# The merge's first band moved into the samples' part of a hybrid decoder layer, with the samples' DMA order, store buffers and semaphore clears changed

### What is the reference?

```python
def layer(x, norm_gain, w_in, conv_w, w_up_conv, w_up_attn, w_out, conv_prev, attend):
    B, T = x.shape[0], x.shape[1]
    xn = rmsnorm(x, norm_gain)
    h = jnp.einsum('btd,dn->btn', xn, w_in)
    cb, cc, cu, cz, q, k, v, az, iq, ik, iw, gc, ga = split_cols(h)
    conv_y, conv_state = short_conv(cc * cu, conv_prev, conv_w)
    y_conv = cb * conv_y * jax.nn.silu(cz)
    ...
    y_attn = attend(q, k, v, iq, iw, ik) * jax.nn.silu(az)
    m = (jax.nn.sigmoid(gc) * jnp.einsum('btc,cd->btd', y_conv, w_up_conv)
         + jax.nn.sigmoid(ga) * jnp.einsum('bta,ad->btd', y_attn, w_up_attn))
    x = x + jnp.einsum('btd,de->bte', m, w_out)
    return x, k, v, ik, conv_state
```

### What was edited?

- One buffer `shared` of the whole program's lifetime holds the prompt's probabilities, then half of the samples' index keys and the first held gather, then the first band of the merge.
- The first band's loads, its SiLU gates, its convolution and its gated products are issued within the samples' part; the merge starts with the up-projections of that band. Its up-projection weight and attention loads wait for the weighing of pair 1.
- The replicas of pairs 2 and 3 are issued before the gathers of pair 2's keys and pair 1's values.
- From step 32 on, the projections' results are held in four buffers instead of two, in space that is free once the selection bias is done.
- One of the 27 weight loads of the prompt part moves from tile 12 to tile 15, so that the counts of the last five tiles read 2, 3, 3, 3, 1 instead of 3, 3, 3, 2, 1.
- The first square root stands before the second tile's square, after a first root on zeros.
- At the end, runs of consecutive semaphores are cleared by one instruction each.

```diff
-        for s in self.sems:
-            self.nc.gpsimd.sem_clear(s)
+        numbers = sorted(s.num for s in self.sems)
+        first = numbers[0]
+        for n, after in zip(numbers, numbers[1:] + [None]):
+            if after != n + 1:
+                self.nc.gpsimd.sem_clear(range(first, n + 1))
+                first = after
...
-REST_LOADS = [0, 0, 1, 1, 1, 1, 1, 2, 2, 2, 2, 2, 3, 3, 3, 2, 1]
+REST_LOADS = [0, 0, 1, 1, 1, 1, 1, 2, 2, 2, 2, 2, 2, 3, 3, 3, 1]
...
+            act.wait_ge(zeroed, 1)
+            o.done(nc.scalar.activation(junk[:, 0:4 * LEAD], zeros[:], ACT.Sqrt))
+            square(0)
+            root(0)
+            for k in range(1, N + 4):
                 if at(k):
                     square(k)
-                if at(k - 1):
+                if k > 1 and at(k - 1):
                     root(k - 1)
...
+FOUR_HELD = 32
...
-        w_rest, rest, hits = c.w_rest, c.rest, c.hits[0:ST]
+        big = m.sb("big", [P, 2 * KEYS])
+        w_rest, hits = c.w_rest, c.hits[0:ST]
+        rest = c.early[:, 2 * D:2 * D + 4 * CHUNKS[0][1]].rearrange("p (s t) -> p s t", s=4)
...
-        kidx = big[:, 0:DB * TPR * ID].rearrange("p (b n) -> p b n", b=DB)
+        kidx = [x.rearrange("p (b n) -> p b n", b=PAIRS) for x in (big[:, 0:PAIRS * TPR * ID], c.shared[:])]
...
-            big[:, 2 * KEYS:], xnT[:, 0:2 * TPR * P], xnT[:, 2 * TPR * P:4 * TPR * P])]
+            c.shared[:], xnT[:, 0:2 * TPR * P], xnT[:, 2 * TPR * P:4 * TPR * P])]
...
+        band = c.first_band = Named()
+        wide_band, parts = 4 * MB, c.shared[:]
+        band.c, band.u = (parts[:, n * (wide_band + 4 * LEAD):(n + 1) * (wide_band + 4 * LEAD)].rearrange(
+            "p (k t) -> p k t", k=4) for n in range(2))
+        at = 2 * (wide_band + 4 * LEAD)
+        band.b, band.z = (parts[:, at + n * wide_band:at + (n + 1) * wide_band].rearrange("p (k t) -> p k t", k=4)
+                          for n in range(2))
+        at += 2 * wide_band
+        band.gate = parts[:, at:at + KC * MB].rearrange("p (k t) -> p k t", k=KC)
+        at += KC * MB
+        band.taps = parts[:, at:at + 12].rearrange("p (j g) -> p j g", j=3)
+        at += 12
+        band.gain, band.part = parts[:, at:at + D], parts[:, at + D:at + D + 512]
+        band.attention, band.az = (c.early[:, 4 * D + n * wide_band:4 * D + (n + 1) * wide_band].rearrange(
+            "p (k t) -> p k t", k=4) for n in range(2))
+        band.conv_in, band.gate_in, band.az_acted, band.z_acted, band.gated, band.convolved = [m.sem(f"band_{n}") for n in (
+            "conv_in", "gate_in", "az_acted", "z_acted", "gated", "convolved")]
...
+        buffers = [i % 2 if i < FOUR_HELD else i % 4 for i in range(len(steps))]
+        stores = [buffers[:i].count(buffers[i]) for i in range(len(steps))]
...
-                sp.dma_start(rest_out[g][n][:, LEAD + t0:LEAD + t0 + width], rest[:, i % 2, 0:width]
-                             ).then_inc(rest_stored[i % 2], 16)
+                sp.dma_start(rest_out[g][n][:, LEAD + t0:LEAD + t0 + width], rest[:, buffers[i], 0:width]
+                             ).then_inc(rest_stored[buffers[i]], 16)
...
             sp.wait_ge(biased, 1)
+            sp.wait_ge(weighted, 2 * (NC + 1))
...
+            sp.wait_ge(k_turned, 2 * NC * PAIRS)
+            for dst, group in ((band.c, R_C), (band.u, R_U)):
+                sp.dma_start(dst, rest_out[group].rearrange("n p t -> p n t")[:, :, 0:LEAD + MB]).then_inc(band.conv_in, 16)
+            for dst, group in ((band.b, R_B), (band.z, R_Z)):
+                sp.dma_start(dst, rest_out[group].rearrange("n p t -> p n t")[:, :, LEAD:LEAD + MB]).then_inc(band.conv_in, 16)
+            for j in range(3):
+                sp.dma_start(band.taps[:, j, :], a["conv_w"][0, j, :].rearrange("(g p) -> p g", p=P),
+                             allow_slow_non_contiguous=True).then_inc(band.conv_in, 16)
+            for n in range(2):
+                sp.dma_start(band.gate[:, 4 * n:4 * n + 4, :], rest_out[R_GA + n].rearrange("n p t -> p n t")[:, :, LEAD:LEAD + MB]
+                             ).then_inc(band.gate_in, 16)
...
-            pool.wait_ge(rest_done, len(steps))
-            keys(2)
-            values(1)
+            pool.wait_ge(w_loaded[(len(loads) - 1) % 2], 16 * ((len(loads) - 1) // 2))
             pool.wait_ge(added, 1)
             replicate(2)
             pool.wait_ge(added, 2)
             replicate(3)
+            pool.wait_ge(rest_done, len(steps))
+            keys(2)
+            values(1)
...
-                    if i >= 2:
-                        act.wait_ge(rest_stored[i % 2], 16 * (i // 2))
-                    nc.scalar.activation(rest[:, i % 2, 0:width], ps_r[:, i % 2, 0:width], ACT.Copy).then_inc(rest_kept, 1)
+                    if i == FOUR_HELD:
+                        act.wait_ge(biased, 1)
+                    if stores[i]:
+                        act.wait_ge(rest_stored[buffers[i]], 16 * stores[i])
+                    nc.scalar.activation(rest[:, buffers[i], 0:width], ps_r[:, i % 2, 0:width], ACT.Copy).then_inc(rest_kept, 1)
...
+            act.wait_ge(*c.first_bands)
+            nc.scalar.activation(band.az, band.az, ACT.Silu).then_inc(band.az_acted, 1)
+            act.wait_ge(band.conv_in, 16 * 7)
+            nc.scalar.activation(band.z, band.z, ACT.Silu).then_inc(band.z_acted, 1)
             keep_att(2)
             keep_att(3)
...
+            dve.wait_ge(band.conv_in, 16 * 7)
+            v.done(nc.vector.tensor_tensor(band.c, band.c, band.u, ALU.mult))
+            for j in range(3):
+                for g in range(4):
+                    dst, tap = band.u[:, g, 0:MB], band.c[:, g, j:j + MB]
+                    if j == 0:
+                        v.done(nc.vector.tensor_scalar(dst, tap, band.taps[:, j, g:g + 1], None, ALU.mult))
+                    else:
+                        v.done(nc.vector.scalar_tensor_tensor(dst, tap, band.taps[:, j, g:g + 1], dst, ALU.mult, ALU.add))
+            v.done(nc.vector.tensor_tensor(band.u[:, :, 0:MB], band.b, band.u[:, :, 0:MB], ALU.mult))
             normalise(3)
+            dve.wait_ge(band.az_acted, 1)
+            nc.vector.tensor_tensor(band.attention, band.attention, band.az, ALU.mult).then_inc(band.gated, 1)
+            dve.wait_ge(band.z_acted, 1)
+            nc.vector.tensor_tensor(band.z, band.z, band.u[:, :, 0:MB], ALU.mult).then_inc(band.convolved, 1)
...
-            load_gate_a(0)
-            load_conv(0)
-            for j in range(3):
-                sp.dma_start(convw[:, j, :], a["conv_w"][0, j, :].rearrange("(g p) -> p g", p=P),
-                             allow_slow_non_contiguous=True).then_inc(taps_in, 16)
             sp.dma_start(up_c[:], a["w_up_conv"].rearrange("l (k p) n -> (l p) k n", p=P)).then_inc(up_c_in, 16)
             load_gate_c(0)
             load_attention(1)
...
-            act.wait_ge(*c.first_bands)
-            gate_attention(0)
             gates(0)
             gate_attention(1)
...
-            dve.wait_ge(*c.first_bands)
-            gate(0)
-            convolve(0)
-            close(0)
             merge_a(0)
             gate(1)
             merge_c(0)
...
+        shared = ctx.enter_context(nc.sbuf_tensor("shared", [P, 2 * TPR * P], F32))
...
-            c.prob = of_prompt("prob", [P, 2, NKV, S])
+            c.prob = c.shared[:].rearrange("p (s v t) -> p s v t", s=2, v=NKV)
```

More of the change, by code:

```diff
@@ L329, in keep_keys @@
                 nc.scalar.activation(ik_to, ps_kt[:, t % 2, 1, 0:rows(t)], ACT.Copy).then_inc(k_kept, 1)
-            for k in range(N + 4):
+            act.wait_ge(zeroed, 1)
[3 more added lines that the diff above has]
+            for k in range(1, N + 4):
                 if at(k):
                     square(k)
-                if at(k - 1):
+                if k > 1 and at(k - 1):
                     root(k - 1)
@@ L1079, in stage_sample_attention @@
         counts = m.sb("counts", [ST, Best.STEPS + 1])
-        big = m.sb("big", [P, 2 * KEYS + 2 * TPR * P])
-        w_rest, rest, hits = c.w_rest, c.rest, c.hits[0:ST]
+        big = m.sb("big", [P, 2 * KEYS])
+        w_rest, hits = c.w_rest, c.hits[0:ST]
+        rest = c.early[:, 2 * D:2 * D + 4 * CHUNKS[0][1]].rearrange("p (s t) -> p s t", s=4)
         masks = c.work.rearrange("p (a n) -> p a n", a=2)
@@ L1119, in stage_sample_attention @@
         first_in = m.sem("first_in")
-        rest_stored = [m.sem(f"rest_stored{s}") for s in range(2)]
+        rest_stored = [m.sem(f"rest_stored{s}") for s in range(4)]
         k_in = [m.sem(f"k_in{p}") for p in range(PAIRS)]
@@ L1148, in _ @@
                 sp.wait_ge(rest_kept, i + 1)
-                sp.dma_start(rest_out[g][n][:, LEAD + t0:LEAD + t0 + width], rest[:, i % 2, 0:width]
-                             ).then_inc(rest_stored[i % 2], 16)
+                sp.dma_start(rest_out[g][n][:, LEAD + t0:LEAD + t0 + width], rest[:, buffers[i], 0:width]
+                             ).then_inc(rest_stored[buffers[i]], 16)
```

(61 more changed lines are left out.)

### What does the profiler show before the change?

How to read it: one execution, slowest core, us unless ns; L and a number is a source line. 1 busy time by engine, 2 the same in 40 slices (tenths; PEclk the granted TensorE clock), 3 DMA queues, 4 the chain that set the end, 5 groups by cost and what they waited for, 6 DMA issues and landing times.

```text
span 2760.2 us, 31087 instructions
## 1 busy us (share of the span) xinstructions
PE 2594.2 (94%) x11618; PEld 1455.7 (53%) x11618; DVE 1849.1 (67%) x3866; ACT 830.2 (30%) x1365; POOL 49.2 (2%) x66
## 2 busy tenths in 40 slices
PE   7999999999999999999999988999999689999997
PEld 5644444454545545454545544545555456676663
DVE  4317889987788989878889898239991114453532
ACT  4222233322233233323332423422021442322220
POOL 0000000000000000000000000011000200000000
PEclk9999999999999999999999999999999889999998
DMA  7211111111111111110101010033134949443325
GB/s 212 58 24 50 45 44 41 36 47 40 35 43 35 50 36 37 31 48 27 42 27 45 24 34 25 25 146 151 54 109 116 276 184 310 154 159 107 134 35 27
DMA packets 212150, 215.30 MB, mean 78 GB/s; under 512 B 76192, under 2 KB 198688, under 8 KB 208352
## 3 DMA queue, kind: packets, MB, share of 16 engines
q1 hardware_dynamic: 204384, 153.13, 19.5%
q0 software_dynamic: 7072, 60.18, 7.0%
q10 hardware_dynamic: 544, 0.00, 0.0%
HBM read 157.56 MB, written 55.72 MB: 77 GB/s over the span
## 4 chain that ended last, share of the span: by engine, by line
PE 76%; DVE 14%; ACT 3%; issue 3%; DMA 2%; another core or an unknown queue 1%; SPq 0%; DVEq 0%; POOL 0%; ACTq 0%; POOLq 0%
PE attn_ps_r L942 24%; PE samp_ps_r L1253 9%; PE merge_ps_y L1820 8%; PE merge_ps_u L1805 8%; DVE early L121 5%; PE attn_ps_p L942 4%; DVE early L855 4%; PE attn_ps_o L1001 4%; PE attn_ps_p L987 3%; PE attn_ps_s L970 3%; PE norm_ps_kv L441 3%; PE attn_ps_s L1019 2%; PE norm_ps_t L472 2%; ACT prob L830 1%; PE samp_ps_t L1310 1%
## 5 line engine op out<-in xcount | busy, mean ns | idle before, releaser
L942 PE MATMUL attn_ps_r<-xnT,early 128*128 128x424 f32 (+2 forms) x2096 | 813.9, 533 | 8.7 <-ACT early L771 5.2
L121 DVE TENSOR_SCALAR_CACHE_REDUCE early<-early 128x384 uint8<-128x384 f32 (+13 forms) x448 | 661.3, 1476 | 13.0
L942 PEld LDWEIGHTS attn_ps_r<-xnT,early 128*128 128x128 f32 x2096 | 380.6, 190 | 323.2 <-issue 321.8
L1253 PE MATMUL samp_ps_r<-xnT,early 128*128 128x424 f32 (+1 forms) x720 | 258.3, 521 | 5.1 <-ACT early L1415 3.4
L790 ACT ACTIVATE attn_relu<-attn_ps_p 128x512 f32<-128x512 f32 (+1 forms) x288 | 151.4, 571 | 311.3 <-PE attn_ps_p L987 311.3
L1820 PE MATMUL merge_ps_y<-merge_w_out,merge_merged 128*128 128x512 f32 (+1 forms) x544 | 234.9, 592 | 0.0
L1253 PEld LDWEIGHTS samp_ps_r<-xnT,early 128*128 128x128 f32 x720 | 137.1, 191 | 124.1 <-issue 117.8
L855 DVE SCALAR_TENSOR_TENSOR early<-attn_relu,early 128x512 f32<-128x512 f32 (+3 forms) x266 | 182.1, 685 | 30.1 <-ACT attn_relu L807 3.0
L942 PE MATMUL attn_ps_p<-xnT,early 128*128 128x424 f32 (+2 forms) x448 | 197.2, 570 | 4.4 <-ACT early L771 3.6
L771 ACT ACTIVATE early<-attn_ps_r 128x424 f32<-128x424 f32 (+1 forms) x119 | 62.2, 523 | 423.7 <-PE attn_ps_r L942 423.2
L970 PE MATMUL attn_ps_s<-kT,qT 64*128 64x512 f32 (+3 forms) x640 | 150.4, 572 | 26.3 <-DVE early L890 20.6
(11 more groups left out here) (239 smaller groups left out, 2382.7 us busy)
## 6 DMA issues: line engine op xcount, KB each, us to landing
rest_t<-early SPq DMA_DIRECT2D x144, 212.0 KB, 1.9
early<-in_w_in SPq DMA_DIRECT2D x102, 256.0 KB, 3.4
early<-in_x_prompt SPq DMA_DIRECT2D x16, 512.0 KB, 3.8
merge_x<-in_x_prompt SPq DMA_DIRECT2D x8, 1024.0 KB, 5.0
out_y_prompt<-merge_y POOLq DMA_DIRECT2D x16, 512.0 KB, 4.2
rest_t<-early SPq DMA_DIRECT2D x36, 208.0 KB, 2.1
merge_ga<-rest_t SPq DMA_DIRECT2D x7, 1024.0 KB, 10.8
merge_gc<-rest_t SPq DMA_DIRECT2D x7, 1024.0 KB, 9.3
```

The costliest lines, as they stand in the source:

```text
L121: self.v.done(self.nc.vector.tensor_scalar(self.hits, self.x, limit, None, ALU.is_ge, ALU.add, accum_out=self.counts[:, n:n + 1]))
L942: ins = nc.tensor.matmul(bank_of(plan.items0[T] + at)[:, 0:width], w_rest[:, n % 2, k, :], c.xnT[:, k, t0:t0 + width], start=(k == 0), sto ...
L1253: ins = nc.tensor.matmul(ps_r[:, i % 2, 0:width], w_rest[:, (slot0 + j) % 2, k, :], c.xnT[:, k, t0:t0 + width], start=(k == 0), stop=(k == ...
```

### How fast was the old version?

| what | value |
|---|---|
| median of 3 runs | 2759.74 us (2757.91 to 2762.31) |
| the profiled execution | 2762.03 us, span 2760.2 us |
| PE busy | 2594.2 us (94%) |
| DVE busy | 1849.1 us (67%) |
| ACT busy | 830.2 us (30%) |
| mean granted TensorE clock | 0.984 |
| share of the ending chain on PE | 76% |

### What was predicted before the run?

The prediction took TensorE to set the end where the change acts. Its terms, 22 + 3 + 9 + 7 = 41 us and about 5 us from the clock, made 46 us, for 2713 us, range 2700 to 2730.

### Faster or slower?

Run time went down by 2.3%.

| | median | range | runs |
|---|---|---|---|
| before | 2760.9 us | 2757.91 to 2762.31 | 4 |
| changed | 2697.22 us | 2692.6 to 2698.31 | 4 |

The ratio is 0.9768, with a 95% interval of 0.9751 to 0.9784: 63.7 us faster.

A forecast was written before the change was run, and what follows sets the result against it.

The forecast's parts named there:

- the move of one weight load between the prompt's tiles: In the prompt part: moving one weight load between tiles is worth nothing sure, so it adds nothing to the sum.
- the clears: At the span's end: one clear of a range replacing some 140 single ones should save about 7 us, an estimate.
- the projections' buffers: In the last projections: four store buffers instead of two during the replica burst remove TensorE's 3.4 us wait, counted as 3.
- the merge's first band: At the merge's start: preparing it inside the samples' part removes 10.9 us of waits, less about 2 us, counted as 9.
- way to a slower kernel: Late convolution loads delay the last pair's normalising, and the moved load opens prompt idle time: about 2768 us; slower 0.03.
- The gathers: In the samples' attention: replicas sent earlier and other loads held back remove 27.4 us of key waits but about 5.
- The clock: On TensorE: less idling keeps its clock at 2.4 GHz, worth about 5 us more.
- the 2 us feared: Before the last two copies of the attention result: two SiLUs now stand there and cost about 2 us.
- The convolution, feared to hold up the last pair: In the samples' part: its loads arrive late, so VectorE's convolution delays the last pair's normalising; part of the 2768 us case.
- The early root: At the kernel's first norm: it saves nothing, since that norm waits for the second tile's mean anyway.

### Why was the prediction wrong?

The direction was right, and every term that the prediction counted was found with its sign. It failed at a term that it set to zero: it called the move of one weight load between the prompt's tiles worth nothing sure. That move gains 12 to 13 us. With the old placing put back into the changed kernel the time was 2709.2 us instead of 2697.2, and the new placing alone made the kernel before 13.2 us faster (2747.6 us). Those 12 to 13 us are most of the 17.7 us by which the forecast gain of 46 us fell short of the measured 63.7. Without them the kernel lies inside the range of 2700 to 2730 us. The rest, some 5 us, lies in terms that were sized too small: the clears, the projections' buffers and the merge's first band.

**The moved load.** Five projections make up one weight load; they take TensorE 28 us, worked out from 113.65 us for 20, and VectorE doesn't wait for them. In tile 12 TensorE sets the pace: with the load there, in the changed kernel with the old placing, it was busy 143.6 of 146 us and VectorE 120.1. Without the load tile 12 became 13.1 us shorter and tile 13 another 6.1. In tile 15 VectorE sets the pace: it was busy 142.0 of 149 us and TensorE 129.4. The load that came in filled time in which TensorE had waited for VectorE, and tile 15 became only 1.3 us longer, tile 16 2.6. The scores' wait for VectorE's softmax step, 15.6 us before between 1480 and 1800 us, is gone after. The load had hidden some waits in tile 12 as well: between 1000 and 1300 us the scores' wait for VectorE rose from 1.4 to 4.9 us, so that its leaving gained 19 us there and not 28. The prediction had no row on the prompt's tiles at all; it looked only where the large waits were and took a placing of equal total work for neutral. Its way to a slower kernel, that the move opens idle time in the prompt part, has the sign the wrong way round.

**The gathers.** Sending the replicas first and holding other loads back was said to save 22 us of waits for keys. In the traces the stretch from the end of the projections to the end of the samples' attention is 25.1 us shorter, a better clock included. The 19.9 us for the last pair's keys came mainly from the order of issue on GpSimd: with the replicas put behind the gathers again a wait of 16.1 us came back and the time rose by 13.5 us. The 7.5 us for pair 2's keys came mainly from 3 MB of loads of another queue: with the hold on them taken away that wait was 6.4 us instead of 1.4, and the time rose by 5.5 us. The Trainium skill, "DMA: Bandwidth & Descriptors", section "Issuing engines are not separate DMA queues", says that transfers started by different engines run on the same DMA engines and interleave; the trace agrees, with 6.4 against 1.4 us of wait when loads issued by SyncE stand beside gathers issued by GpSimd. Of the 27.4 us of waits for keys the prediction left about 5 us standing; 1.4 us stayed, and some 2.5 us of waits for ScalarE's copies of the keys appeared in their place.

**The clock.** The prediction expected about 5 us from less idling, spread over the stretch. The granted clock rose from 0.86 to 0.97 of 2.4 GHz between 2150 and 2200 us. Before, 16 transposes took 3.77 us right after each of TensorE's two waits for keys, and 2.04 us (twice 1.02) when it had been running. An estimate from the chains: right behind the arrival of the keys, transposes and scores took 4.1 us longer than the same work further on, and in the changed kernel 1.9 us longer, so that the clock gave back about 2 us here. Together with 2.4 us in the merge, told below, that is near the 5 us expected, but no run measured it apart.

**The projections' buffers.** Four buffers instead of two were said to be worth about 3 us, by TensorE's own wait of 3.4 us. The last 20 projections became 5.4 us shorter, 119.05 to 113.65 us. With two buffers put back beside the replicas' traffic TensorE waited 4.5 us and the time rose by 6.6 us; so this term was somewhat too small.

**The first band.** Preparing the merge's first band early was said to be worth 9 us; 12.8 us were gained between the end of the samples' attention and the first output projection, by the two traces alone. Of this, 10.9 us of waits became 1.1 us. The 192 matmuls ahead of the first output projection took 43.36 us in one piece, where before 64 took 15.58 us and 128 took 30.18 us, 45.76 us together. These 2.4 us go with the granted clock, 0.83 before between 2260 and 2300 us, and after 0.91 between 2220 and 2240 and 1.00 between 2240 and 2260; they belong to the clock's term. The two SiLUs that now stand before the last two copies cost TensorE at most the 1.1 us and not the 2 us feared. The convolution, feared to hold up the last pair, was done on VectorE at 2210.7 us, 8.2 us before TensorE's result for the last pair let VectorE go on. This part was not undone by itself.

**The clears.** The 7 us were an estimate, without a row for a single clear. The stretch from the last store's issue to the end fell from 13.7 to 4.6 us, 9.2 us between unrounded times (the prediction's 13.2 us count from the issue's end). With single clears and the old place of the root put back it was 14.2 us and the time rose by 8.1 us.

**The early root.** It was said to save nothing, and no gain can be seen. The reason given, that the first norm waits for the second tile's mean anyway, is only half of it: the first tile's transposes did start 1.3 us earlier, at 11.72 us against 13.06 without the early root. The second tile's transposes did not follow, 17.04 against 17.11 us, since its norm stands behind the third tile's mean on VectorE.

### What carries over to other kernels?

Where filler work of one engine is spread over stages, ask of each stage which engine sets its pace: moving the same work from a stage where its own engine is the limit to one where another engine is the limit gains time though nothing is removed, here 12 to 13 us for one weight load. Read the waits of every stage that a diff touches, a list of constants included, and not only of the stage that the change is named for. When a transfer is late, look at what stands ahead of it in its own queue and at what other queues move at the time, for the two can hold up different transfers.

### What was not expected of the hardware?

Clearing the program's semaphores one by one at its end took some 9 us more than clearing them by range. That is more than the store that it follows, which landed 2.9 us after its issue. From the last store's issue to the end it was 13.7 us before, 4.6 us with clears by range, and 14.2 us with single clears put back.
